# Row sums of softmax: every fourth key block's add done by GpSimd in a second accumulator

**Profiler page.** The page is one execution under the profiler, slowest core; times in us unless marked ns, Lnnn a source line. Parts: engine busy times, 40 slices in busy tenths (PEclk is TensorE's granted clock), DMA queues, the critical chain, the costliest instruction groups (busy, mean ns, idle before and its releaser), DMA issues.

```text
span 3831.0 us, 61983 instructions; the slowest of 8 cores (3794.8 to 3831.0 us)
## 1 busy us (share of the span) xinstructions
PE 2847.2 (74%) x20185; PEld 1316.3 (34%) x20185; DVE 2322.1 (61%) x2640; ACT 1777.2 (46%) x2000; POOL 465.9 (12%) x458
## 2 busy tenths in 40 slices
PE   3556454669888888888888888176669976779788
PEld 1212121243535353435343433032224432334333
DVE  4565644658888888888888888222311135652662
ACT  2343433438787777787778787111111112320330
POOL 3132221200000000000000000323332211000000
PEclk9677777879999999999999999576679987889989
DMA  5323121020000000000000000600043224444443
GB/s 132 89 63 94 50 88 36 0 51 2 22 3 22 3 21 4 21 4 21 4 20 5 20 6 1 156 1 1 1 55 34 23 88 50 50 71 91 54 64 74
DMA packets 148783, 152.78 MB, mean 40 GB/s; under 512 B 42368, under 2 KB 105984, under 8 KB 148480
## 3 DMA queue, kind: packets, MB, share of 16 engines
q0 software_dynamic: 88464, 55.36, 11.0%
q1 hardware_dynamic: 60016, 93.47, 8.4%
HBM read 176.88 MB, written 8.39 MB: 48 GB/s over the span
## 4 chain that ended last, share of the span: by engine, by line
PE 41%; DVE 29%; ACT 12%; issue 9%; DMA 5%; POOL 3%; DVEq 1%; ACTq 0%; POOLq 0%; SPq 0%
PE psum L310 28%; DVE big L1101 16%; ACT big L823 12%; DVE big L1092 7%; POOL big L1451 3%; PE psum L588 2%; DMA big<-xq 2%; DVE big L1166 2%; DVE big L1311 2%; PE psum L592 2%; PE psum L590 2%; PE psum L606 1%; PE psum L615 1%; DMA big<-xkv 1%; PE psum L633 1%
## 5 line engine op out<-in xcount | busy, mean ns | idle before, releaser
L310 PE MATMUL psum<-big 128*128 128x512 bf16 (+3 forms) x7015 | 1432.6, 362 | 663.4 <-ACT big L823 194.9
L823 ACT ACTIVATE big<-psum,big 128x1024 bf16<-128x1024 f32 (+3 forms) x1204 | 1286.5, 1084 | 575.6 <-PE psum L310 230.5
L1101 DVE TENSOR_TENSOR big<-big 128x1024 f32<-128x1024 bf16 (+4 forms) x1127 | 1340.3, 1191 | 254.1 <-ACT big L823 171.4
L310 PEld LDWEIGHTS psum<-big 128*128 128x128 bf16 x7015 | 611.7, 103 | 1474.7 <-issue 976.6
L823 ACT ACTIVATE big<-psum 128x512 bf16<-128x512 f32 (+5 forms) x489 | 300.6, 643 | 819.6 <-PE psum L310 749.2
L1092 DVE SCALAR_TENSOR_TENSOR big<-psum,big 128x1023 f32<-128x1023 f32 (+5 forms) x551 | 379.6, 721 | 286.3 <-ACT big L823 265.8
L1451 POOL TENSOR_TENSOR big<-big 128x512 bf16<-128x512 f32 (+5 forms) x326 | 368.3, 1152 | 1139.4 <-DVE big L1092 527.4
L588 PE MATMUL psum<-big 64*128 64x512 bf16 x1024 | 386.5, 377 | 55.5 <-ACT big L823 24.0
L1101 DVE TENSOR_TENSOR big<-psum,big 128x512 f32<-128x512 f32 (+3 forms) x192 | 109.9, 605 | 499.8 <-ACT big L823 224.9
L589 PE MATMUL psum<-big 64*128 64x512 bf16 x1024 | 391.9, 383 | 0.0
L591 PE MATMUL psum<-big 64*128 64x512 bf16 x1024 | 387.6, 379 | 0.0
(11 more groups left out here) (80 smaller groups left out, 2006.7 us busy)
## 6 DMA issues: line engine op xcount, KB each, us to landing
big<-xkv SPq DMA_DIRECT2D x16, 2048.0 KB, 15.1
big<-xq SPq DMA_DIRECT2D x12, 2048.0 KB, 10.6
big<-wup POOLq DMA_DIRECT2D x44, 512.0 KB, 6.2
big<-big SPq DMA_DIRECT2D x224, 64.0 KB, 2.0
big<-wdn POOLq DMA_DIRECT2D x16, 704.0 KB, 8.5
out<-big SPq DMA_DIRECT2D x32, 256.0 KB, 3.8
big<-posk SPq DMA_DIRECT2D x8, 512.0 KB, 4.1
big<-wC POOLq DMA_DIRECT2D x8, 512.0 KB, 24.7
```

What stands on the lines that cost most here:

```text
L310: inst = e.matmul(out, lhsT=l, rhs=rh, start=(i == 0), stop=(i == len(pairs) - 1))
L823: return e.activation(out=out, in_=in_, func=func, **kw)
L1101: return e.tensor_tensor(out=out, in0=in0, in1=in1, op=op)
```

**Old kernel.**

| what | value |
|---|---|
| median time | 3,827.99 us |
| profiled execution, its time | 3,832.79 us |
| its span, slowest core | 3,831.0 us |
| spans of the 8 cores | 3,794.8 to 3,831.0 us |
| TensorE busy | 2,847.2 us (74%) |
| VectorE busy | 2,322.1 us (61%) |
| ScalarE busy | 1,777.2 us (46%) |
| GpSimd busy | 465.9 us (12%) |

**Reference program.**

```python
def attend(q_blk):
    s = jnp.einsum('bqhd,bkhd->bhqk', q_blk, k).astype(jnp.float32) * scale
    p = jax.nn.softmax(s, axis=-1).astype(v.dtype)
    return jnp.einsum('bhqk,bkhd->bqhd', p, v)
```

**Patch.** VectorE adds the key blocks with n % 4 = 0, 1, 2 to `accS`. GpSimd adds those with n % 4 = 3 to an accumulator of its own, `accG`, doubled as `accS` is. ScalarE's wait before it overwrites a buffer names the engine that adds from it. TensorE sums both accumulators, with four fp32 matmuls for a block where there were two. The tile `rinv` is gone: the inverse is written over the block's `accS`, and the first copy into an `accS` waits for the normalisation of two blocks earlier.

```diff
-    rinv = mem.alloc(1024, F32, "B")
+    accG = [mem.alloc(1024, F32, "B") for _ in range(2)]
...
+    def dve_adds(n):
+        return 3 * (n // 4) + min(n % 4 + 1, 3)
+    def pool_adds(n):
+        return (n + 1) // 4
...
         def sums(b):
-            e.wait_ge(p_acc, 64 * (b + 1))
+            e.wait_ge(p_acc, 48 * (b + 1))
+            e.wait_ge(p_accg, 16 * (b + 1))
...
-            e.matmul(PB[6], lhsT=onesf, rhs=accS[b % 2][:, 0:512], start=True, stop=True)
-            e.matmul(PB[7], lhsT=onesf, rhs=accS[b % 2][:, 512:1024], start=True, stop=True).then_inc(p_sum, 1)
+            chain(e, PB[6], [(onesf, accS[b % 2][:, 0:512]), (onesf, accG[b % 2][:, 0:512])])
+            chain(e, PB[7], [(onesf, accS[b % 2][:, 512:1024]), (onesf, accG[b % 2][:, 512:1024])]).then_inc(p_sum, 1)
...
         def inverse(b):
             e.wait_ge(p_sum, b + 1)
-            if b > 0:
-                e.wait_ge(p_o, b)
-            act(rinv, psum[:, 6 * 512:8 * 512], AF.Ln).then_inc(p_ln, 1)
+            a = accS[b % 2]
+            act(a, psum[:, 6 * 512:8 * 512], AF.Ln).then_inc(p_ln, 1)
             e.wait_ge(p_ln, b + 1)
-            act(rinv, rinv, AF.Exp, scale=-1.0).then_inc(p_inv, 1)
+            act(a, a, AF.Exp, scale=-1.0).then_inc(p_inv, 1)
...
             if n >= NP:
                 e.wait_ge(p_pv, n - NP + 1)
                 e.wait_ge(p_v2a, n - NP + 1)
-                e.wait_ge(p_acc, n - NP + 1)
+                if (n - NP) % 4 == 3:
+                    e.wait_ge(p_accg, pool_adds(n - NP))
+                else:
+                    e.wait_ge(p_acc, dve_adds(n - NP))
...
-            tt(OT[:, h, qb * 1024:(qb + 1) * 1024], Ot, rinv, ALU.mult).then_inc(p_o, 1)
+            tt(OT[:, h, qb * 1024:(qb + 1) * 1024], Ot, accS[b % 2], ALU.mult).then_inc(p_o, 1)
...
         for n in range(64 * NBLK):
-            e.wait_ge(p_exp, n + 1)
             if kt == 0:
+                e.wait_ge(p_exp, n + 1)
                 if b > 1:
-                    e.wait_ge(p_sum, b - 1)
+                    e.wait_ge(p_o, b - 1)
                 e.tensor_copy(out=a, in_=Pb[n % NP]).then_inc(p_acc, 1)
-            else:
-                e.wait_ge(p_acc, n)
+            elif kt % 4 != 3:
+                e.wait_ge(p_exp, n + 1)
+                e.wait_ge(p_acc, dve_adds(n) - 1)
                 tt(a, Pb[n % NP], a, ALU.add).then_inc(p_acc, 1)
...
+        for n in range(3, 64 * NBLK, 4):
+            b, kt = divmod(n, 64)
+            a = accG[b % 2]
+            e.wait_ge(p_exp, n + 1)
+            if kt == 3:
+                if b > 1:
+                    e.wait_ge(p_sum, b - 1)
+                e.tensor_copy(out=a, in_=Pb[n % NP]).then_inc(p_accg, 1)
+            else:
+                e.wait_ge(p_accg, pool_adds(n) - 1)
+                tt(a, Pb[n % NP], a, ALU.add).then_inc(p_accg, 1)
```

More of the change, by code:

```diff
@@ L289, in build @@
     d_qx, d_kx = sem("d_qx"), sem("d_kx")
-    p_s, p_exp, p_pv, p_acc, p_sa, p_v1a, p_v1b, p_v2a = [sem("p_" + n) for n in ("s", "exp", "pv", "acc", "sa", "v1a", "v1b", "v2a")]
+    p_s, p_exp, p_pv, p_acc, p_accg, p_sa, p_v1a, p_v1b, p_v2a = [sem("p_" + n) for n in ("s", "exp", "pv", "acc", "accg", "sa", "v1a", "v1b", "v2a")]
     k_h1, w_h1 = sem("k_h1"), sem("w_h1")
```

**Estimate beforehand.** VectorE's and GpSimd's adds, taken as serial, were to bound the attention stage: about 1,610 us for groups, plus 20 and some 30 us, about 1,660 us, 115 us more than before. Forecast 3,940 us, range 3,850 to 4,040 us.

**Effect.** The edit cost 1.6% of the run time.

The changed kernel is 1.6% slower: its ratio to the kernel before is 1.0161, 95% interval 1.0143 to 1.0179. It took 3,887.8 to 3,890.6 us, against a median of 3,827.65 us before.

The account below looks back on a forecast made before the run.

Parts of the forecast that it names:

- The step from the trace: Attention stage: VectorE's and GpSimd's adds, each with two SBUF operands, taken as serial; four blocks need 3 x 1.22 + 2.35 us.
- One period for every group of four key blocks: Attention stage: 6.0 us serial, 6.2 to 6.4 us with handovers; about 1,610 us over 256 groups.
- The term for GpSimd's add: Within each group of four key blocks: GpSimd's one moved add takes some 2.35 us.
- 50 us for the block ends: Ends of attention blocks: 16 normalisations, 20 us, plus some 30 us of stalls, with twice the fp32 matmuls for sums.
- 1,544 us for the stage before: Attention stage of the kernel before: its 1,024 key blocks estimated at 1,544 us of the span.
- The strongest way to the other side: Attention stage: exclusion only partial, VectorE's backlog and TensorE's waits go, about 3,755 us; faster by over 0.2%: chance 0.17.

**Why the prediction was right, and where its sizes were off.**

**The cause.** The change made the kernel slower because VectorE's add (two operands in SBUF) and GpSimd's add (two operands in SBUF) do not run at the same time. With each of GpSimd's 240 full adds replaced by three writes (2.85 us together), and every wait, every VectorE add and both sums left in place, the kernel took 3,694 us; with the adds it takes 3,887 us. So what GpSimd reads costs 193 us. Relieving VectorE of a quarter of its adds was worth 3,694 - 3,826 = -132 us, with the doubled fp32 matmuls for the sums in place, which cost 24 us by themselves (with two instead of four for each block the changed kernel took 3,863 us). Together that is the measured +61 us. A part of the 193 us may be TensorE's clock, and no run separates it: between 1,300 and 2,200 us it was granted 1.00 of full speed in the kernel that only writes and 0.98 in the changed one.

**The step from the trace was right.** The prediction said that the two engines' adds run one after the other. It took this from one place in an earlier stage of the kernel before, where VectorE's add of 0.67 us took 1.38 us beside an add of GpSimd. In the changed kernel one VectorE add in each four takes 3.203 us instead of 1.225 us, beside a GpSimd add of 2.14 us, in stretches without K and V work. The Trainium skill, page "SBUF — State Buffer", section "Who interferes with whom", states it as a rule: a VectorE instruction with two SBUF inputs contends with a GpSimd instruction that reads SBUF, and not with one that only writes it. Both halves of that rule agree with the runs here: 3.203 us beside the add, 1.224 to 1.227 us beside the three writes (19 adds, 1,425-1,455 us).

**The size was too large**: 3,940 us and about 115 us of loss were forecast, 3,889 us and 62 us came, inside the range. Three terms were off:

- *One period for every group of four key blocks, 6.2 to 6.4 us*, added up as three VectorE adds, one GpSimd add and 0.2 to 0.4 us of handovers. Measured: 5.97 us without K and V work and 5.74 us with it (median). The term for GpSimd's add was mis-sized: the prediction took 2.35 us, from a form with two fp32 inputs; with a bf16 input the add takes 2.14 us and delays VectorE by 1.98. The handovers cost nothing, they overlap by some 0.15 us; but the 0.1 us between two VectorE adds, which the sum left out, comes to the same 0.3 us, and that is luck. And the sum had no term that tells the groups with K and V work apart. There the V eviction, whose only input is PSUM, runs in 0.68 us beside GpSimd's add. So the stretches with K and V work, which the prediction had losing a little, won: 109.1 us for 72 key blocks instead of 113.0. The 144 and 112 groups come to 144 x 5.97 + 112 x 5.74 = 1,503 us instead of some 1,610.
- *50 us for the block ends*: 20 us for the 16 normalisations, 30 us for stalls and the added fp32 matmuls. The stage measured 1,587.7 us from the first exp to the end of the last (850.33 to 2437.98), so they are worth about 85 us. The added matmuls are 24 us of that; what the rest consists of was not taken apart.
- *1,544 us for the stage before*, carried over from its middle; measured in the same way it was 1,523.5 us (855.45 to 2378.93).

-107, +35 and +20 us take the forecast 115 us to about 63. The three errors partly cancel, so the total is closer than the largest term.

**The strongest way to the other side** was that the engines exclude each other only in part and the kernel comes to about 3,755 us. They exclude each other for 1.98 of 2.14 us, the whole add but the overlap at the handover. Had they not, the gain would even have been larger than that figure said: with GpSimd busy but not reading, the kernel took 3,694 us.

**What to carry to other kernels.**

Before work is moved from VectorE to GpSimd, count the SBUF inputs of what stays and of what moves, and look in the trace for one place where such a pair overlaps; where both read SBUF and VectorE has two inputs, add the two times instead of taking the larger one. The move can still pay where VectorE was what held the others up and has instructions with a PSUM source to run meanwhile. In the stretches with K and V evictions four key blocks took 6.14 us before, 5.20 us with GpSimd's adds cut to 2 of 1,024 columns, and 5.74 us with its full adds, so the relief was larger than the exclusion. In the others they took 5.0 to 5.3 us before, 4.97 us with next to no reading by GpSimd, and 5.97 us with its full adds: hardly a relief, and 1.0 us of exclusion. An engine's busy time is no measure of its work when another can block it: VectorE had 256 instructions fewer and 58 us more of busy time.

**What the runs showed of the hardware that was not expected.**

- The exclusion holds for the whole instruction, whether GpSimd reads one input or two, and in both directions. A VectorE add with two SBUF inputs (1.225 us alone) that begins during an add or a copy of GpSimd, more than 0.15 us before its end, ends 1.07 to 1.09 us after it, in all 247 cases of the changed kernel's stage (one core) and in 417 of 418 with copies in place of the adds. GpSimd's add took 3.04 us instead of 2.14 where VectorE's add had begun first, and its copy 1.84 us instead of 1.04. No run here shows an instruction that was stopped once it had begun.
- Each handover between the engines overlaps by 0.14 to 0.15 us. So two GpSimd copies of 1.04 us in place of each add delayed VectorE's adds by 1.50 us, and one add of 2.14 us by 1.98 us.
- Three GpSimd writes of 128x1024 fp32 (0.95 us each) beside VectorE adds with two SBUF inputs delayed neither of them. But the copy from SBUF to SBUF with which VectorE starts its accumulator, 0.69 us in the kernel before, took 1.27 us when it began during such a write, and the next write, which began during the copy, took 1.32 us. So that copy, unlike the add, and GpSimd's writes get in each other's way. It comes once in each block. The kernel that only writes, core 2, GpSimd and VectorE:

```profile
1461.92 2.02 POOL L1524 MEMSET big<- 128x1024 f32 x2 [1.97 <-ACT big L832]
1464.06 1.32 POOL L1527 MEMSET big<- 128x1024 f32 x1
...
1463.21 1.27 DVE L1311 CAST big<-big 128x1024 f32<-128x1024 bf16 x1 [0.87 <-ACT big L832]
```
